# Up projection of two MLP layers: five units' plain-row products first, the last unit begun earlier, six banks in the down half

### What does this kernel compute?

```python
def sq_relu_mlp(h, w_up, w_down):
    return jnp.square(jax.nn.relu(h @ w_up)) @ w_down
...
    for i in range(DEPTH):
        ...
        h = modulate(rmsnorm(x, norm_mix_g[i]), sh1, sc1)
        ...                                   # m: the mixer of the layer
        x = x + g1[:, None, :] * m
        h = modulate(rmsnorm(x, norm_ffn_g[i]), sh2, sc2)
        x = x + g2[:, None, :] * sq_relu_mlp(h, w_up[i], w_down[i])
    y = rmsnorm(x, final_norm_g)
```

### Which lines change?

The order of products changes: products 1 and 2 of five units come first, then the other five products of each of these, then whole units, and the last two units are interleaved so that products 1 and 2 of the last one come earlier. For the early products only half of a unit's weights is loaded (`araw_half`); the weights of units 0 and 1 are then loaded again in full. Copies of product 1 are held in five buffers that later become the tile of product 3, and the tiles of products 2 and 5 share the buffer `cb`. ScalarE and VectorE get a new order at the start of the half, and the first group of hidden rows is loaded and split earlier. The down half goes round six banks in place of three. Inside a product the loop over chunks becomes the outer one.

```diff
 PRODUCTS = (1, 6, 2, 7, 5, 4, 3)
-A_SEQ = ([(0, 1), (1, 1), (0, 2), (1, 2)] + [(j, p) for j in range(2) for p in (6, 7, 5, 4, 3)]
-         + [(j, p) for j in range(2, UNITS) for p in PRODUCTS])
+AHEAD_UNITS = 5
+A_SEQ = ([(0, 1), (1, 1), (0, 2), (1, 2), (2, 1), (3, 1), (2, 2), (4, 1), (3, 2), (4, 2)]
+         + [(j, p) for j in range(AHEAD_UNITS) for p in (6, 7, 5, 4, 3)]
+         + [(j, p) for j in range(AHEAD_UNITS, UNITS - 2) for p in PRODUCTS]
+         + [(UNITS - 2 + i, p) for i, p in ((0, 1), (0, 6), (0, 2), (0, 7), (1, 1), (0, 5), (1, 2), (0, 4), (0, 3),
+                                            (1, 6), (1, 7), (1, 5), (1, 4), (1, 3))])
 A_AT = {jp: q for q, jp in enumerate(A_SEQ)}
 A_N = len(A_SEQ)
...
+        araw_half = [at(f"araw_half{i}", [P, KT8, P], F32, araw[i // 2].manual_sbuf_range[0] + 4096 * (i % 2))
+                     for i in range(4)]
         sab = put("sab", [P, 3, 4, P])
-        p1b = put("p1b", [P, 2, 2, QR])
-        u2b, u3b, c22b, c11b = (put(name, [P, 2, QR]) for name in ("u2b", "u3b", "c22b", "c11b"))
+        u2b = [put(f"u2b{i}", [P, 2, QR]) for i in range(4)]
+        u2b.append(at("u2b4", [P, 2, QR], F32, cst.manual_sbuf_range[0] + 4 * (C_EH + 4)))
+        assert C_EH + 4 + 2 * QR <= C_1
+        u3b, cb = (put(name, [P, 2, QR]) for name in ("u3b", "cb"))
...
-        B_PARTS = (1, 2, 6, 7, 5, 4, 3)
+        HI_PARTS = (1, 2, 5, 6, 4, 7, 3)
+        LO_PARTS = (1, 2, 6, 7, 5, 4, 3)
...
+        def is_ahead(j, p):
+
+            return j < AHEAD_UNITS and p in (1, 2)
+
         def a_block(q):
 
             j, p = A_SEQ[q]
+            if is_ahead(j, p):
+                w = araw_half[j if j < 4 else 2]
+                return w[:, 0:4, :] if p == 1 else w[:, 4:8, :]
             w = araw[j % 2]
             return {1: w[:, 0:4, 0:P], 2: w[:, 4:8, 0:P], 4: w[:, 4:8, P:2 * P], 7: w[:, 0:4, P:2 * P],
                     5: sab[:, 0], 6: sab[:, 1], 3: sab[:, 2]}[p]
 
+        HALVES_IN = (2, 3)
+        HOME_IN = tuple(n + UNITS // 2 for n in HALVES_IN)
+
+        def load_araw_half(sp, layer, j):
+            i = j if j < 4 else 2
+            sp.dma_start(araw_half[i][:, :, :], w_up[layer, :, 256 * j:256 * j + P].rearrange(
+                "(k p) c -> p k c", p=P)).then_inc(araw_in[i // 2], 16)
+
...
         def psum_of(j, p):
 
             if p in (1, 2):
-                return pair[1 if j == 1 else 0]
+                return pair[{1: 1, 3: 1, 4: 2}[j] if j in (1, 3, 4) else 0]
             if p == 6:
-                return pair[0 if j < 2 else 1]
+                return pair[0 if j == 0 else 1]
             return pair[2] if p in (7, 4) else pair[3]
 
         def a_product(pe, layer, q, free=()):
 
             j, p = A_SEQ[q]
             J = UNITS * layer + j
+            U = UNITS * layer
             o = psum_of(j, p)
             for f in free:
                 pe.wait_ge(*f)
-            if p == 1 and j >= 2:
-                pe.wait_ge(c11_read, J)
-                pe.wait_ge(u2_done, J)
+            if p == 1:
+                if j in (2, 3):
+                    pe.wait_ge(c11_read, J - 1)
+                elif j == 4:
+                    pe.wait_ge(bs_scaled, layer + 1)
+                elif j >= 5:
+                    pe.wait_ge(c11_read, J)
+                    pe.wait_ge(u2_done, U + 1)
             elif p == 2:
                 pe.wait_ge(p1_copied, J + 1)
             elif p == 6:
-                pe.wait_ge(c11_read, J + 1 if j < 2 else J)
-                if j:
+                if j == 0:
+                    pe.wait_ge(c11_read, U + 3)
+                elif j == 1:
+                    pe.wait_ge(c11_read, U + 4)
+                else:
                     pe.wait_ge(u2_done, J)
             elif p == 7:
                 if j:
                     pe.wait_ge(c_read, 3 * J - 1)
                 else:
-                    pe.wait_ge(bs_scaled, layer + 1)
+                    pe.wait_ge(c11_read, U + 5)
             elif p == 5:
                 if j:
                     pe.wait_ge(c_read, 3 * J)
@@ -914,9 +960,9 @@
                 pe.wait_ge(c_read, 3 * J + 1)
             pe.wait_ge(al_ready, A_N * layer + q + 1)
             more = p in (2, 3)
-            for k in range(4):
-                for c in range(2):
-                    r = slice(c * QR, (c + 1) * QR)
+            for c in range(2):
+                r = slice(c * QR, (c + 1) * QR)
+                for k in range(4):
                     if j == 0 and c == 0 and (p < 3 or k % 2 == 0):
                         pe.wait_ge(bl_ready, bl_count(layer, p, k))
...
+                    sp.wait_ge(al_ready, a_count(1, 2))
+                    load_araw(sp, layer, 0)
                     for j, p in A_SEQ:
+                        if (j, p) == (2, 2):
+                            sp.wait_ge(al_ready, a_count(2, 2))
+                            load_araw_half(sp, layer, 4)
+                            sp.wait_ge(al_ready, a_count(4, 2))
+                            load_araw(sp, layer, 1)
+                        if p == 5 and j < AHEAD_UNITS:
+                            weights_in(j + 2)
+                        if (j, p) == (UNITS - 2, 5):
+                            hidden_in(0)
                         if p in (2, 5, 4, 3):
-                            if (j, p) == (0, 5):
-                                weights_in(2)
-                            if (j, p) == (UNITS - 1, 2):
-                                hidden_in(0)
                             tile_out(j, p)
-                            if (j, p) == (0, 3):
-                                weights_in(3)
-                            if p == 2 and 2 <= j < UNITS - 2:
-                                weights_in(j + 2)
-                            if (j, p) == (UNITS - 1, 2):
-                                down_in(0)
-                                down_in(1)
-                                hidden_in(1)
+                        if p == 2 and AHEAD_UNITS <= j < UNITS - 2:
+                            weights_in(j + 2)
+                        if (j, p) == (UNITS - 2, 3):
+                            down_in(0)
+                            down_in(1)
+                            hidden_in(1)
...
                     def p1_out(j):
                         J = J0 + j
                         act.wait_ge(a_done, a_count(j, 1))
-                        if J >= 2:
-                            act.wait_ge(u2_done, J - 1)
-                        act.activation(p1b[:, j % 2], psum_of(j, 1)[:, :, 0:QR], ACT.Copy).then_inc(p1_copied, 1)
+                        if J >= AHEAD_UNITS:
+                            act.wait_ge(c12_st, 16 * (J - AHEAD_UNITS + 1 if j >= AHEAD_UNITS else J0))
+                        act.activation(u2b[j % AHEAD_UNITS][:, :, :], psum_of(j, 1)[:, :, 0:QR], ACT.Copy).then_inc(p1_copied, 1)
 
                     def c11_out(j):
                         J = J0 + j
                         act.wait_ge(a_done, a_count(j, 2))
                         if J:
                             act.wait_ge(c11_st, 16 * J)
-                        act.activation(c11b[:, :, :], psum_of(j, 2)[:, :, 0:QR], ACT.Relu).then_inc(c11_read, 1)
+                        if j >= AHEAD_UNITS:
+                            act.wait_ge(c22_st, 16 * J)
+                        elif J0:
+                            act.wait_ge(c22_st, 16 * J0)
+                        act.activation(cb[:, :, :], psum_of(j, 2)[:, :, 0:QR], ACT.Relu).then_inc(c11_read, 1)
 
                     def c11_square(j):
                         act.wait_ge(c11_read, J0 + j + 1)
-                        act.activation(c11b[:, :, :], c11b[:, :, :], ACT.Square).then_inc(c11_ready, 1)
+                        act.activation(cb[:, :, :], cb[:, :, :], ACT.Square).then_inc(c11_ready, 1)
 
                     def samples_in():
...
 
+                    def upper(q):
+                        a_upper(act, layer, q, (a_done, Q0 + q - 3))
+
+                    def c11(j):
+                        c11_out(j)
+                        c11_square(j)
+
                     norm_root(act, n_in, 1 if front_done else 0)
-                    for q in range(2 if front_done else 0, 4):
-                        a_upper(act, layer, q)
-                    if front_done:
-                        p1_out(0)
-                        p1_out(1)
-                    else:
+                    if not front_done:
+                        for q in range(4):
+                            a_upper(act, layer, q)
                         for i in range(KT8):
                             rows_shifted(act, layer, i)
                             front_upper(act, layer, i)
-                            if i >= 6:
-                                p1_out(i - 6)
+                    p1_out(0)
+                    upper(4)
+                    p1_out(1)
+                    upper(5)
+                    c11(0)
+                    upper(6)
                     samples_in()
-                    for i in range(KT8, 2 * KT8):
```

(158 more changed lines are left out.)

### What does the profiler show before the change?

The page is one execution under the profiler, slowest core; times in us unless marked ns, Lnnn a source line. Parts: engine busy times, 40 slices in busy tenths (PEclk is TensorE's granted clock), DMA queues, the critical chain, the costliest instruction groups (busy, mean ns, idle before and its releaser), DMA issues. The chain is left out here.

```text
span 2364.9 us, 37128 instructions
## 1 busy us (share of the span) xinstructions
PE 2176.3 (92%) x14604; PEld 1994.3 (84%) x14604; DVE 1330.6 (56%) x2497; ACT 821.6 (35%) x1380; POOL 819.7 (35%) x547
## 2 busy tenths in 40 slices
PE   5998899689988699999999999885999998999998
PEld 4886489345588699999999999875999998999998
DVE  1524789877434855555545554358655555545553
ACT  3304578656534422233111111445222322111114
POOL 4110111257646344444222222432544442222224
PEclk8998999889999799999999999897999999999999
DMA  8554473500043133334322222000333334322211
GB/s 276 166 168 127 117 247 117 179 19 1 1 136 99 43 103 109 109 108 160 124 82 82 82 88 67 27 29 27 105 109 100 102 122 146 120 86 82 83 47 74
DMA packets 202346, 240.64 MB, mean 102 GB/s; under 512 B 16269, under 2 KB 171133, under 8 KB 202165
## 3 DMA queue, kind: packets, MB, share of 16 engines
q1 hardware_dynamic: 195517, 223.85, 29.0%
q10 hardware_dynamic: 4160, 8.65, 1.0%
q0 software_dynamic: 2496, 5.77, 0.9%
HBM read 190.45 MB, written 46.24 MB: 100 GB/s over the span
## 5 line engine op out<-in xcount | busy, mean ns | idle before, releaser
L923 PE MATMUL pair<-bh,awh 128*128 128x264 f32 x1792 | 516.2, 288 | 45.9 <-DVE bl L836 31.1
L539 POOL TENSOR_TENSOR wlo<-wraw,whi 128x1024 fp32r<-128x1024 f32 x99 | 258.7, 2614 | 850.6 <-ACT whi L535 850.6
L566 PE MATMUL pair<-hidh,whi 128*128 128x352 f32 x1536 | 500.9, 326 | 21.1 <-DVE hidl L2469 13.3
L925 PE MATMUL pair<-bl,awh 128*128 128x264 f32 x1792 | 513.7, 287 | 0.0
L926 PE MATMUL pair<-bh,awl 128*128 128x264 f32 x1792 | 513.2, 286 | 0.0
L567 PE MATMUL pair<-hidl,whi 128*128 128x352 f32 x1536 | 495.1, 322 | 0.0
L568 PE MATMUL pair<-hidh,wlo 128*128 128x352 f32 x1536 | 494.8, 322 | 0.0
L578 DVE SCALAR_TENSOR_TENSOR x<-pair,mod,x 128x352 f32<-128x352 f32 (+1 forms) x432 | 247.0, 572 | 423.9 <-PE pair L568 417.1
L923 PEld LDWEIGHTS pair<-bh,awh 128*128 128x128 f32 x1792 | 344.0, 192 | 47.9 <-issue 35.0
L535 ACT ACTIVATE whi<-wraw 128x1024 fp32r<-128x1024 f32 x99 | 104.6, 1059 | 717.9 <-PE pair L568 696.9
L925 PEld LDWEIGHTS pair<-bl,awh 128*128 128x128 f32 x1792 | 344.1, 192 | 0.0
(11 more groups left out here) (303 smaller groups left out, 3145.9 us busy)
## 6 DMA issues: line engine op xcount, KB each, us to landing
hidr<-hid_rows SPq DMA_DIRECT2D x16, 2112.0 KB, 10.0
araw<-in_w_up_dram SPq DMA_DIRECT2D x32, 1024.0 KB, 5.7
wraw<-in_w_down_dram SPq DMA_DIRECT2D x64, 512.0 KB, 3.4
mraw_i<-in_w_mod_dram SPq DMA_DIRECT2D x20, 1024.0 KB, 6.3
mraw_q<-in_w_mod_dram SPq DMA_DIRECT2D x12, 1024.0 KB, 5.4
hid_rows<-c11b SPq DMA_DIRECT2D x32, 264.0 KB, 2.3
hid_rows<-c22b SPq DMA_DIRECT2D x32, 264.0 KB, 2.0
hid_rows<-u3b SPq DMA_DIRECT2D x32, 264.0 KB, 2.0
```

Of the source, the lines that this page charges most:

```text
L539: pool.tensor_tensor(wlo[:, slot, :], wraw[:, slot, :], whi[:, slot, :], ALU.subtract).then_inc(lo_ready, 1)
L566: pe.matmul(out, a, hi[:, kr, r], start=(n == 0), stop=False)
L923: pe.matmul(o[:, c, 0:QR], wh, bh[p][:, k, r], start=(k == 0 and not more), stop=False, skip_group_check=True)
L925: pe.matmul(o[:, c, 0:QR], wh, bl[p][:, k, r], start=False, stop=False, skip_group_check=True)
```

### How fast was the old version?

| part of the page | before |
|---|---|
| time, median of 3 | 2365.08 us |
| profiled execution: its time, its span | 2366.9 us, 2364.9 us |
| TensorE matmuls: busy, instructions | 2176.3 us (92%), 14604 |
| VectorE busy | 1330.6 us (56%) |
| ScalarE busy | 821.6 us (35%) |
| GpSimd busy | 819.7 us (35%) |
| mean granted clock of TensorE | 0.955 |

### What did the forecast say?

The prediction took TensorE to bound both MLPs, so the change could only fill gaps: 2365 - 28 (start of up halves) - 14 (turn) - 12 (banks) = 2311, say 2310 us, range 2294 to 2332.

### What happened to the run time?

Change in run time: -2.4%.

The changed kernel takes 2310.28 us (median of four runs, 2304.45 to 2311.38), the kernel before in the same comparison 2365.30 us: a ratio of 0.9759, with a 95% interval of 0.974 to 0.9779. The prediction was 2310 us. The profiled execution has a span of 2307.3 us, 57.6 us less than that of before.

A forecast was written before the change was run, and what follows sets the result against it.

The forecast's parts named there:

- Six early products: Start of each up half: 17 us of ready work per layer ahead of TensorE's wait, 14 counted, 28 us in all.
- VectorE's chain stays as long: Start of the up half: VectorE's chain up to the first summed row was claimed to keep its length.
- ScalarE's new waits: Start of the up half: new waits in ScalarE's queue, with 14 of the 17 us counted as gain per layer.
- the fifth unit's first tile: ScalarE's queue, start of up half: it waits for the store of the fourth's, before two row splits; no separate size.
- The turn: From up to down: hidden rows loaded and split before the last products end; 14 us with the slow clock behind the gap.
- Six banks: Down half: six banks for three take away nearly all 12.9 us of waits for VectorE to empty a bank; 12 us.
- The order of chunks: Inside a product: changes neither loads nor matmuls, so nothing gained or lost.
- The rival: Shared result-tile buffer: a 2.3 us store landing in each of 32 units adds 74 us, 2384 us; slower overall given 0.05.

### Why was the prediction right, and which of its terms were off?

The main cause of the gain is that TensorE, which sets the time in both MLPs, no longer stands idle as long as it did in three places. The change adds no matmul and takes none away (14604 before and after); its wait for summed rows fell from 31.1 to 6.6 us, against 10.8 us of new waits for ScalarE's copies, that at the turn from up to down from 13.3 to 0.8 us, that for banks of the down half from 12.9 to 5.0 us. Each part was measured by itself: the start of the up half alone takes 22.8 us off, putting the turn back costs 16.6 us, putting three banks back costs 20.6 us in the time, of which 17.1 us lie in the down halves. The kernel went from 2365.30 to 2310.28 us, 55 us, with 2310 us forecast.

The mechanism was right in all three places. That the total came out within 1 us is luck: one term was too large, one too small, one put at nothing cost 3 us, and runs of one kernel swing by more than that.

- *Six early products, 17 us of ready work in each layer, would fill 28 us of the start in both.* The mechanism is right: with VectorE's new order but no product moved the kernel took 2366.21 us, the same as before, so the filling does it and not the order. The size was too large: 22.8 us in the time, 25.0 us in the two up halves. TensorE's idle time there fell by less, from 42.0 us of waits for VectorE to 24.1 us for VectorE and ScalarE with the new start alone; the rest fits the granted clock, which was 0.50 in ten microseconds of the start before and 0.68 there in the changed kernel. The step that failed is that VectorE's chain stays as long and that ScalarE's new waits cost only 3 us of each layer's 17. TensorE does the first six of its ten early products, then stands idle for 4.9 us in layer 0 and 4.4 us in layer 1 until ScalarE has copied the result of the fifth; the lower parts of summed rows cost it another 6.6 us. From the first scaled row of the second half to the end of the first lower part, VectorE's chain in layer 1 took 1636.87 - 1616.65 = 20.2 us before, 19.7 us with its new order alone, and 1613.45 - 1588.44 = 25.0 us in the changed kernel: 4.3 us of that are waits for ScalarE's row shifts, and the same six sums run 1.9 us longer than with the new order alone (9.37 against 7.44 us), beside GpSimd's splits of the early weights; the lower parts behind them come out 1.0 us sooner. ScalarE, in its fixed order, waits 2.33 us for a half load of weights ahead of four row shifts. That wait alone is not the cause: with it moved out of the way the kernel took 2311.6 us, no less, and the chain 26.7 us; TensorE's waits for ScalarE fell by 6.6 us and those for VectorE rose by 2.8 us. What would shorten the start is not shown.
- *On ScalarE the fifth unit's first tile waits for the store of the fourth's, ahead of two row splits.* This was foreseen and is a small part: that wait is recorded with 1.50 us in layer 0 and not at all in layer 1. When ScalarE was spared the wait for the load, a wait of 2.8 us for a store of the same buffer came up in both layers.
- *The turn would give 14 us, idle gap and slow clock together.* Putting it back cost 16.6 us in the time, with runs that spread over 11 us, and 14.4 us in the stretches of both MLPs. Right within that spread; behind the gap ten microseconds hold 57 matmuls at a granted clock of 0.87 in place of 65 at 1.00.
- *Six banks would give 12 us, the recorded idle time.* The step that failed is the price of a wait. Of the 34 waits only 28 were in the down halves, 7.8 us of recorded idle time; the other six, 5.0 us, lie elsewhere and stayed. Yet three banks made these halves 17.1 us longer. A short wait of 0.28 us costs 0.55 us in the spacing of the matmuls around it, 15.4 us in all 28.
- *The order of chunks changes nothing.* It costs: the unit's period is 20.39 us with the chunk loop outside and 20.30 us with it inside, 2 x 16 x 0.09 = 3 us in both layers if it holds for every unit. It is in the time of 2310 us and was made up for elsewhere.
- *The rival, one store landing in the path of every unit, 74 us.* It did not come: with the chunk order put back but the shared buffer kept, the period is the old 20.30 us, so in the steady part the products between its two uses cover the 2.3 us landing.
- A part of the profiled gain of 57.6 us is no merit of the change. The layer between the two MLPs, whose code is the same, took 99.3 us before and 94.7 us after, and the other kernels had 93.8 to 99.2 us there.

### What carries over to other kernels?

Price a wait of TensorE by the spacing of starts around it, not by the idle time in the row: here a wait of 0.28 us cost 0.55 us. When independent work is moved into a gap, ask which helpers it takes along, here GpSimd's splits, a new load and a place in ScalarE's queue, and whether they stand in the way of the chain that the gap was waiting for. Where unchanged code swings by 5 us between profiled kernels, settle small terms by a period or a wait in the trace, not by the total.

### What did the runs show of the hardware?

VectorE's sums slow down beside GpSimd. Two pairs of row sums of 128x1056 in the changed kernel, layer 0 (VectorE's timeline), and the engines in just these stretches:

```profile
785.28 2.41 DVE L857 TENSOR_TENSOR br<-br,br 128x1056 f32<-128x1056 f32 x2
...
803.37 4.62 DVE L857 TENSOR_TENSOR br<-br,br 128x1056 f32<-128x1056 f32 x2
```

```profile
core 0: us, PE busy (x) PEld busy (x) DVE busy (x) ACT busy (x) POOL busy (x), PEclk, DMA share, GB/s
785.28:787.69 2.41, 0.75 (x7) 0.54 (x5) 2.41 (x3) 0.34 (x1) 0.00 (x0) 1.00 0.55 165
...
803.37:807.99 4.62, 4.62 (x40) 4.59 (x38) 4.62 (x3) 3.12 (x5) 3.50 (x2) 1.00 0.18 62
```

With GpSimd idle the pair takes 2.41 us, with GpSimd busy for 3.50 us of it 4.62 us. GpSimd loses too: two of its splits there took 2.31 us each, the next one of the same shape 1.27 us. ScalarE and TensorE are busier in the second stretch as well, but they are not the cause. In the kernel before, layer 1, a pair of sums and then a pair of lower parts of the same size:

```profile
1636.79:1639.21 2.42, 2.42 (x13) 2.42 (x12) 2.42 (x4) 1.09 (x1) 0.00 (x0) 0.50 0.00 0
1639.19:1641.62 2.43, 2.43 (x13) 2.43 (x12) 2.43 (x3) 2.38 (x3) 0.69 (x1) 0.50 0.00 0
```

They took 2.42 us with TensorE busy throughout and GpSimd idle, and 2.43 us with ScalarE busy for 2.38 us of it and GpSimd for 0.69 us; in the changed kernel a pair of lower parts took 2.41 us with TensorE busy throughout at a granted clock of 1.00. The Trainium skill, "SBUF — State Buffer", section "SBUF: two separate sides", says that VectorE and GpSimd share one pair of ports under an exclusive lock, which a VectorE operation with two SBUF inputs needs as well when the GpSimd operation reads SBUF, and that the one that comes second waits; the 2.41 and 4.62 us agree with it.

The order in which matmuls take turns between two banks changes their rate: three to a bank and then the other gives 20.30 us for the 168 matmuls of 264 columns of a unit, twelve to a bank 20.39 us, in every whole unit of both layers. Why is not shown.

The granted clock of the same code can differ from one kernel's profile to another's. In the layer between the MLPs, first before and then after the change, the same two groups of eight matmuls (start, duration, instruction) and the stretch that they lie in:

```profile
1526.09 2.08 PE L2617 MATMUL pair<-band,hrow 128*128 128x144 f32 x8
1528.24 1.75 PE L2617 MATMUL pair<-band,hrow 128*128 128x144 f32 x8
...
1525.00:1530.00 5.00, 4.88 (x29) 4.91 (x29) 0.00 (x0) 2.87 (x3) 2.35 (x1) 0.66 0.11 28
```

```profile
1502.05 1.12 PE L2716 MATMUL pair<-band,hrow 128*128 128x144 f32 x8
1503.15 1.20 PE L2716 MATMUL pair<-band,hrow 128*128 128x144 f32 x8
...
1500.00:1505.00 5.00, 3.85 (x34) 3.88 (x35) 0.00 (x0) 4.50 (x6) 1.93 (x1) 1.00 0.12 30
```

TensorE had stood idle for 3.6 and 2.1 us shortly before, in both. At a mean granted clock of 0.66, between TensorE's two levels, the groups take 2.08 and 1.75 us, at 1.00 they take 1.12 and 1.20 us. From the first of these groups on, the next 102 matmuls of the layer, with no idle time recorded between them, take 16.5 us before and 11.6 us after: that is the swing of about 5 us in "between". What decides between the two is not shown.
